# Memory tiles among the latents' tiles, and spatial mixing by pairs, in a two-layer encoder trunk on one core

## The chip, the cores and the metric

The kernel runs on one core of one Trainium2 chip. The metric is device time in microseconds. Three runs of the kernel before took 3511.54, 3511.73 and 3512.96 us; the median is 3511.73.

## The reference, cut to what matters

Two groups of tokens (2048 and 512) go through the same two layers; each group has 256 rows of memory. Layer 0 mixes by attention with low-rank latents (12 heads), layer 1 by spatial gating in chunks of 128 tokens; both have a memory cross-attention of 4 heads, a SiLU gate and an output projection.

```
h = rmsnorm(x, ln_g[i])
layer 0: q_lat, kv_lat, k_pe, q_mem, gate = split(h @ w_in_a)
         o_mix = mla_mixer(...)            # rmsnorm of latents, @ w_uq, @ w_ukv, rope, softmax
layer 1: uv, q_mem, gate = split(h @ w_in_b);  u, v = split(gelu(uv));  v = rmsnorm(v)
         mixed = einsum('gts,bcsgd->bctgd', w_s, chunks(v)) + b_s      # 8 groups of 96 columns
         o_mix = u * mixed
o_mem = memory_attention(q_mem, rmsnorm(mem, mem_norm_g[i]) @ w_mem_kv[i], ...)
x = x + (concat(o_mix, o_mem) * silu(gate)) @ w_out[i]
```

All of it is in fp32, and D_MODEL is 1024.

## The kernel before, in words

Tokens are cut into 20 tiles of 128 (TILES), the memory rows into 4 (MEM_TILES). An fp32 product is three matmuls of fp32r parts (`product`, L169): high by high, high by low, low by high. The program is a row of stages with a barrier between them: latents, heads, attention, gate_memory and gated_output of layer 0, spatial, gate_memory and gated_output of layer 1. Each engine has its own list of instructions, written out by hand in order, and waits for the others by semaphores; an engine that waits lets nothing behind it in its list pass.

`Plan` and `Weights` (L92 to L166) bring a stage's weights in row blocks: SP loads them into a few slots ahead (`load_ahead`), ACT rounds a block to its high part (`round_hi`, L155), DVE takes the low part (`take_lo`, L160), PE waits block by block (`ready`). A plan that is not `in_turn` takes its parts by turns (uq0, ukv0, uq1, ...). The slots of the next stage are loaded from SP once the last block of this one is split (`load_following`).

`NormTranspose` (L201) normalises and turns a tile: SP loads it, ACT squares and sums (L251), POOL takes the root (L262), DVE scales it by root and gain (`scale`, L270), PE turns it in two halves of four transposes (`turn`, L281), ACT rounds each half (`round_hi`, L291), DVE takes its low part (`take_lo`, L298), SP stores it to `hT` for gate_memory. In latents the two halves have a PSUM bank each, in spatial one bank serves both: a turn into a bank waits for the low part of the half that was in it. Latents and spatial both run it over 24 tiles, the 20 of tokens first and then the 4 of memory, each with its own layer's memory gain; the loop's middle is a loop on the device, its ends are unrolled (`run_tiles`, L189).

In latents a step of PE is: turn tile i+1 (both halves), products of tile i, turn of the normalised latents of tile i−1 (L376). In spatial it is: first half of the turn of tile i+1, products of tile i with the second half in their middle, turn of the mixed tile i−2 (L1989), mixing of tile i−1: 8 groups of three matmuls of 96 columns. The products of the next tile wait for gelu (L2021), which empties the one accumulator.

In gated_output (L1788) DVE multiplies a tile of mixer output by the gate (L1875 with the divisor of the softmax, layer 0 alone; L1879), ACT rounds the product (L1862), DVE takes its low part (L1884), PE multiplies by w_out, DVE adds x (L1892). The first tile goes through before the 8 weight blocks, all others after them. SP's order is: first tile, remaining weight blocks, second tile, x, next stage's weights, and then a tile in each step (L1815).

Of the kernel before, what the change touches and what calls it, by code (L numbers as in the profile page):

```python
# [200 lines left out]
class NormTranspose:  # L201
# [3 lines left out]
    N = TILES + MEM_TILES  # L205

    def __init__(self, s, K, rows_of, g_x, g_mem, hT, banks, used):

        self.K, self.rows_of, self.g_x, self.g_mem, self.hT = K, rows_of, g_x, g_mem, hT
        self.banks, self.used = banks, used  # L210
        self.x = s.sb("n_x", [P, 2, D])
        self.xs = s.sb("n_xs", [P, 2, D])
        self.junk = s.sb("n_junk", [P, D])
        self.ms, self.mse, self.rstd = (s.sb(n, [P, 2]) for n in ("n_ms", "n_mse", "n_rstd"))
        self.gx = s.sb("n_gx", [P, D])
        self.gm = s.sb("n_gm", [P, D])
        self.h = s.sb("n_h", [P, 2, 2, D], F32R)
# [5 lines left out]
        self.stored = [s.sem(f"n_stored{u}") for u in range(2)]  # L223

    def load_gains(self, sp):
        sp.dma_start(self.gx[:], self.g_x.broadcast_to([P, D])).then_inc(self.g_in, 16)
        sp.dma_start(self.gm[:], self.g_mem.broadcast_to([P, D])).then_inc(self.g_in, 16)

    def load(self, sp, t):
        if t.within(self.N):  # L230
            after(sp, self.xs_in, t.n - 1)
            sp.dma_start(self.x[:, t.slot, :], self.rows_of(t.n)).then_inc(self.x_in[t.slot], 16)

    def store(self, sp, t):
        if t.within(self.N):
            sp.wait_ge(self.lo_in, t.n * 2 + 2)
            sp.dma_start(self.hT[bass.ds(t.n, 1)].rearrange("o p a n -> (o p) a n"),
                         f32(self.h[:, t.slot])).then_inc(self.stored[t.slot], 16)

    def all_stored(self, sp):  # L240
        for u in range(2):
            sp.wait_ge(self.stored[u], 16 * self.N // 2)

    def square(self, act, t, other=None, behind=0):

        if t.within(self.N):
            act.wait_ge(self.x_in[t.slot], t.half * 16 + 16)
            after(act, self.sq, t.n)
            if other:
                after(act, other, min(t.n + 1 - behind, TILES) if t.known else t.n + (1 - behind))  # L250
            act.activation(self.junk[:], self.x[:, t.slot, :], ACT.Square, scale=float(D) ** -0.5,  # L251
                           accum_out=self.ms[:, t.slot:t.slot + 1]).then_inc(self.sq, 1)

    def root(self, pool, t):
        if t.within(self.N):
            u = slice(t.slot, t.slot + 1)
            pool.wait_ge(self.sq, t.n + 1)
            after(pool, self.xs_in, t.n - 1)
            pool.tensor_tensor(self.mse[:, u], self.ms[:, u], self.K.eps[:, 0:1],
                               ALU.add).then_inc(self.eps_in, 1)  # L260
            pool.wait_ge(self.eps_in, t.n + 1)
            pool.tensor_tensor(self.rstd[:, u], self.mse[:, u], self.K.mhalf[:, 0:1],  # L262
                               ALU.pow).then_inc(self.rstd_in, 1)

    def scale(self, dve, t):
        if t.within(self.N):
            g = self.gm if t.known and t.n >= TILES else self.gx
            dve.wait_ge(self.rstd_in, t.n + 1)
            after(dve, self.turned, (t.n - 1) * 2)
            dve.scalar_tensor_tensor(self.xs[:, t.slot, :], self.x[:, t.slot, :],  # L270
                                     self.rstd[:, t.slot:t.slot + 1], g[:], ALU.mult,
                                     ALU.mult).then_inc(self.xs_in, 1)

    def turn(self, pe, t, half):
        if t.within(self.N):
            if half == 0:
                pe.wait_ge(self.xs_in, t.n + 1)
            after(pe, self.lo_in, t.n * 2 + (half + 1 - self.banks))
            for k in range(KD // 2):
                kk = half * (KD // 2) + k  # L280
                m = pe.transpose(self.pt[half % self.banks][:, k * P:(k + 1) * P],  # L281
                                 self.xs[:, t.slot, kk * P:(kk + 1) * P], self.K.ident[:])
            m.then_inc(self.turned, 1)

    def round_hi(self, act, t, half):
        if t.within(self.N):
            act.wait_ge(self.turned, t.n * 2 + (half + 1))
            if half == 0:
                after(act, self.stored[t.slot], t.half * 16)
                after(act, self.used, min(t.n - 1, TILES) if t.known else t.n - 1)  # L290
            act.copy(self.h[:, t.slot, 0, half * BLK:(half + 1) * BLK],  # L291
                     self.pt[half % self.banks][:]).then_inc(self.hi_in, 1)

    def take_lo(self, dve, t, half):
        if t.within(self.N):
            hs = slice(half * BLK, (half + 1) * BLK)
            dve.wait_ge(self.hi_in, t.n * 2 + (half + 1))
            dve.tensor_tensor(self.h[:, t.slot, 1, hs], self.pt[half % self.banks][:],  # L298
                              f32(self.h[:, t.slot, 0, hs]), ALU.subtract).then_inc(self.lo_in, 1)

    def ready(self, pe, t):

        pe.wait_ge(self.lo_in, t.n * 2 + 2)
# [3 lines left out]
def latents(nc, K, A, plan, following, rows_of, hT, latT, kpe_all):  # L307
# [4 lines left out]
    with Space(nc, "lat") as s:  # L312
# [13 lines left out]
        norm = NormTranspose(s, K, rows_of, A["ln_g"][0:1, :], A["mem_norm_g"][0:1, :], hT, 2, mm)  # L326
        with nc.Block() as block:

            @block.sync
            def _(sp):  # L330
                norm.load(sp, Tile(0, 0))
                norm.load_gains(sp)
                norm.load(sp, Tile(0, 1))
                plan.load_ahead(sp)
                sp.dma_start(g[:], A["g_lat"].broadcast_to([P, QL + KVL])).then_inc(g_in, 16)
                norm.load(sp, Tile(0, 2))
                norm.load(sp, Tile(0, 3))
                norm.store(sp, Tile(0, 0))
                w.load(sp)

                def step(j, u):
                    norm.load(sp, Tile(j, u, 4))
                    norm.store(sp, Tile(j, u, 1))
                    t = Tile(j, u, -1)
                    if t.within(TILES):
                        sp.wait_ge(lo_in, t.n + 1)
                        sp.dma_start(latT[bass.ds(t.n, 1)].rearrange("o p a n -> (o p) a n"),
                                     f32(st[:, t.slot])).then_inc(stored[t.slot], 16)

                run_tiles(sp, 3, step)  # L350
# [5 lines left out]
            def _(pe):  # L356
                def products(t):
                    norm.ready(pe, t)
                    after(pe, normed, t.n - 1)
                    after(pe, kpe_in, t.n - 1)  # L360
                    a = acc[t.slot]
                    for k in range(KD):
                        if t.known and t.n == 0:
                            w.ready(pe, "wkv", k)
                        hh, hl = (norm.h[:, t.slot, n, k * P:(k + 1) * P] for n in range(2))
# [6 lines left out]
                def turn(t):  # L372
                    pe.wait_ge(normed, t.n + 1)
                    after(pe, lo_in, t.n)
                    for k in range(LATK):
                        m = pe.transpose(pt[:, k * P:(k + 1) * P], ln[:, t.slot, k * P:(k + 1) * P],  # L376
                                         K.ident[:])
                    m.then_inc(turned, 1)

                norm.turn(pe, Tile(0, 0), 0)  # L380
                norm.turn(pe, Tile(0, 0), 1)

                def step(j, u):
# [4 lines left out]
                    if Tile(j, u, -1).within(TILES):  # L388
                        turn(Tile(j, u, -1))

                run_tiles(pe, 3, step)

            @block.scalar
            def _(act):
                norm.square(act, Tile(0, 0))
                norm.square(act, Tile(0, 1))
                norm.round_hi(act, Tile(0, 0), 0)
                norm.round_hi(act, Tile(0, 0), 1)
                w.round_hi(act)

                def square(t):
                    a = acc[t.slot]
                    act.wait_ge(mm, t.n + 1)
# [1836 lines left out]
```

## Time and profile before

| | us |
|---|---|
| median of three runs | 3511.73 |
| the profiled execution | 3515.25 |
| its span in the trace | 3513.4 |
| PE busy | 3294.5 (94%) |
| DVE busy | 2004.9 (57%) |
| ACT busy | 1686.0 (48%) |
| POOL busy | 1375.8 (39%) |

By the first instruction of the stage that follows, the stages lie at 0 to 214 us (latents), to 525 (heads), to 1734 (attention), to 2143 (gate_memory, layer 0), to 2395 (gated_output), to 2868 (spatial), to 3277 (gate_memory, layer 1) and to 3513 (gated_output). PE is the busiest engine in every one, and its busy share is lowest where stages meet. Times in rows are counted from the span's start.

### The profile page before, as it was taken

What the parts mean: (1) busy time and instruction counts of PE and PEld (TensorE: products, weight loads), DVE (VectorE), ACT (ScalarE), POOL (GpSimd) and SP (SyncE); (2) the same over time, 40 slices, a digit from 0 to 9 for tenths busy, and PEclk for the clock granted to TensorE, in tenths of its full rate; (3) what the DMA queues carried; (4) which work ended last, traced back from release to release, by engine and by line L of the source; (5) the groups of instructions that cost most, each with busy time, mean ns of one, the idle gap of its engine ahead of it and who ended that gap; (6) DMA issues with size and microseconds to landing.
All of it is one profiled execution on the core that took longest, in us unless ns stands there. A gap on an engine that the chain in (4) does not pass through costs nothing. (4 is left out here: it accounts for less than half of the span.)

```text
span 3513.4 us, 47934 instructions
## 1 busy us (share of the span) xinstructions
PE 3294.5 (94%) x17708; PEld 2786.2 (79%) x17708; DVE 2004.9 (57%) x2897; ACT 1686.0 (48%) x2412; POOL 1375.8 (39%) x914
## 2 busy tenths in 40 slices
PE   8969969999999999999799996996999979999899
PEld 7968847777777777777589996885888869999787
DVE  4447768888888888888543333443333343333432
ACT  4446637777777777777644443002222234444300
POOL 1147738888888888888600000000000010000000
PEclk9979979999999999999999998998999979999999
DMA  7769982222222122221233225885222253222565
GB/s 282 257 235 306 311 238 58 67 64 67 62 67 48 40 64 67 64 67 26 99 141 108 82 91 156 224 231 188 86 94 91 98 201 123 97 86 83 153 194 160
DMA packets 380403, 454.50 MB, mean 129 GB/s; under 512 B 51512, under 2 KB 317112, under 8 KB 365616
## 3 DMA queue, kind: packets, MB, share of 16 engines
q1 hardware_dynamic: 380208, 451.91, 42.1%
q8 instruction: 122, 2.00, 0.2%
q14 instruction: 73, 0.60, 0.1%
HBM read 262.07 MB, written 189.64 MB: 129 GB/s over the span
## 5 line engine op out<-in xcount | busy, mean ns | idle before, releaser
L1241 POOL TENSOR_TENSOR at_acc<-at_acc,at_ph 128x1024 f32<-128x1024 f32 x288 | 690.9, 2399 | 76.5 <-ACT at_ph L1167 55.5
L1167 ACT ACTIVATE at_ph<-at_sc 128x1024 fp32r<-128x1024 f32 x408 | 418.6, 1026 | 324.3 <-PE at_sc L1087 324.3
L1275 DVE TENSOR_TENSOR at_pl<-at_sc,at_ph 128x1024 fp32r<-128x1024 f32 x408 | 498.5, 1222 | 129.7 <-ACT at_sc L1168 129.3
L1261 DVE TENSOR_REDUCE at_mx<-at_mxp 128x1 f32<-128x512 f32 x816 | 521.6, 680 | 24.4 <-PE at_mxp L1098 24.0
L1168 ACT ACTIVATE at_sc<-at_sc 128x1024 f32<-128x1024 f32 x408 | 415.6, 1019 | 0.0
L171 PE MATMUL gm_gate<-gm_h,gm_g_hi 128*128 128x256 f32 x1280 | 366.9, 287 | 0.0
L172 PE MATMUL gm_gate<-gm_h,gm_g_hi 128*128 128x256 f32 x1280 | 362.1, 283 | 0.0
L173 PE MATMUL gm_gate<-gm_h,gm_g_lo 128*128 128x256 f32 x1280 | 361.9, 283 | 0.0
L1083 PE MATMUL at_sc<-at_qt,at_kt 97*128 97x512 f32 x816 | 330.7, 405 | 3.6 <-DVE at_pl L1275 1.6
L1085 PE MATMUL at_sc<-at_qt,at_kt 96*128 96x512 f32 x816 | 325.1, 398 | 0.0
L1112 PE MATMUL at_o_hi<-at_ph,at_v 128*128 128x512 f32 x816 | 322.1, 395 | 2.1 <-DVE at_half L1280 2.1
L1087 PE MATMUL at_sc<-at_qt,at_kt 96*128 96x512 f32 x816 | 322.7, 395 | 0.0
L1114 PE MATMUL at_o_lo<-at_pl,at_v 128*97 128x512 f32 x816 | 321.4, 394 | 0.0
L1098 PE MATMUL at_mxp<-at_kt,at_qt 96*128 96x512 f32 x816 | 275.7, 410 | 24.5 <-DMA at_kt<-kT 19.7
L1582 POOL TENSOR_TENSOR gm_rstd<-gm_mean,all_mhalf 128x4 f32<-128x4 f32 x40 | 40.3, 1008 | 645.1 <-DVE gm_mean L1727 645.1
L171 PE MATMUL ou_acc<-ou_o_hi,ou_og 128*128 128x512 f32 x640 | 252.6, 395 | 40.8 <-DVE ou_o_lo L160 33.0
L172 PE MATMUL ou_acc<-ou_o_lo,ou_og 128*128 128x512 f32 x640 | 251.9, 394 | 0.0
L173 PE MATMUL ou_acc<-ou_o_hi,ou_og 128*128 128x512 f32 x640 | 251.5, 393 | 0.0
L172 PEld LDWEIGHTS gm_gate<-gm_h,gm_g_hi 128*128 128x128 f32 x1280 | 245.5, 192 | 0.9
L171 PEld LDWEIGHTS gm_gate<-gm_h,gm_g_hi 128*128 128x128 f32 x1280 | 245.4, 192 | 0.9
L173 PEld LDWEIGHTS gm_gate<-gm_h,gm_g_lo 128*128 128x128 f32 x1280 | 245.3, 192 | 0.0
L1098 PEld LDWEIGHTS at_mxp<-at_kt,at_qt 96*128 96x128 f32 x816 | 155.8, 191 | 90.6 <-DVE at_mx L1261 33.2
(245 smaller groups left out, 7237.1 us busy)
## 6 DMA issues: line engine op xcount, KB each, us to landing
gm_h<-hT SPq DMA_DIRECT2D x48, 1024.0 KB, 7.2
hT<-lat_n_h SPq DMA_DIRECT2D x24, 1024.0 KB, 6.2
hT<-sg_n_h SPq DMA_DIRECT2D x24, 1024.0 KB, 3.8
qT<-hd_stq SPq DMA_DIRECT2D x60, 384.0 KB, 6.3
kT<-hd_stk SPq DMA_DIRECT2D x120, 192.0 KB, 3.6
at_qt<-qT SPq DMA_DIRECT2D x60, 384.0 KB, 3.6
at_kt<-kT SPq DMA_DIRECT2D x24, 960.0 KB, 9.9
sgT<-gm_sg SPq DMA_DIRECT2D x80, 256.0 KB, 2.1
```

Of the source, the lines that this page charges most:

```text
L171: pe.matmul(out, a_hi, w_hi, start=first, stop=False)
L172: pe.matmul(out, a_hi, w_lo, start=False, stop=False)
L173: return pe.matmul(out, a_lo, w_hi, start=False, stop=last)
L1083: pe.matmul(sc[g][:, b, :], kt[:, c.kv, 0, ks], qt[:, c.quad, 0, :], start=True, stop=False)
L1085: pe.matmul(sc[g][:, b, :], kt[0:QK, c.kv, 0, ks], qt[0:QK, c.quad, 1, :], start=False, stop=False)
L1087: m = pe.matmul(sc[g][:, b, :], kt[0:QK, c.kv, 1, ks], qt[0:QK, c.quad, 0, :], start=False, stop=True)
L1098: pe.matmul(mxp[n % 2][:], qt[0:QK, c.quad, 0, qn * P:(qn + 1) * P], kt[0:QK, c.kv, 0, kb * BLK:(kb + 1) * BLK], start=True, stop=True).th ...
L1167: act.activation(ph[:, g], sc[g % 2][:], ACT.Exp, scale=SCALE).then_inc(p_hi, 1)
L1168: act.activation(sc[g % 2][:], sc[g % 2][:], ACT.Exp, scale=SCALE).then_inc(p_in, 1)
L1241: pool.tensor_tensor(acc[:, c.slot, :], f32(ph[:, (g - 1) % 4]).rearrange("p b n -> p (b n)") if t == 1 else acc[:, c.slot, :], now, ALU.a ...
L1261: dve.tensor_reduce(mx[:, n:n + 1], mxp[n % 2][:], AX.X, ALU.max).then_inc(mx_in, 1)
L1275: dve.tensor_tensor(pl[:, g], sc[g % 2][:], f32(ph[:, g]), ALU.subtract).then_inc(p_lo, 1)
```

## The change

`NormTranspose` takes a list of tiles in the order in which they run, and each tile's gain. In latents the list has 28 entries: after the token tiles 3, 5, 7, 9, 11, 13, 15 and 17 comes a memory tile, first the four with layer 0's gain, then the same four with layer 1's; `hT` has 8 memory rows for them, and gate_memory reads those of its layer. There are three slots for a turned tile, before two. Spatial has token tiles alone, one gain, two slots. All loops of both stages are unrolled. In spatial the mixing takes two tiles at once, 24 matmuls of 192 columns for a pair: its first half in the middle of an even tile's products, the second half behind them; the two turns of a mixed pair lie in the same places of the odd tile. Gelu is two instructions of 768 columns.

The plans of heads and spatial are `in_turn`, so uq's blocks come before ukv's and w_s last. In the first tiles' rounding, spatial puts the first half of the second tile behind four weight blocks, and gated_output puts the second tile's product behind four weight blocks, its low part behind all eight.

```diff
+    def between(self, a, b):
+        first = self.at[a] + 1 if a >= 0 else 0
+        return range(first, self.at[b] + 1 if b in self.at else self.N) if a < TILES - 1 else ()
...
@@ latents, PE
-                    norm.turn(pe, Tile(j, u, 1), 0)
-                    norm.turn(pe, Tile(j, u, 1), 1)
-                    if Tile(j, u).within(TILES):
-                        products(Tile(j, u))
+                    for n in norm.between(i, i + 1):
+                        for half in range(2):
+                            norm.turn(pe, n, half)
+                    if here(i):
+                        products(i)
...
@@ latents, DVE
+                    ahead = list(norm.between(i + 1, i + 2))
+                    for n in norm.between(i, i + 1):
+                        norm.take_lo(dve, n, 0)
+                        if ahead:
+                            norm.scale(dve, ahead.pop(0))
+                        norm.take_lo(dve, n, 1)
+                    for n in ahead:
+                        norm.scale(dve, n)
...
@@ gated_output, ACT and DVE
-                w.round_hi(act)
-                for i in range(1, TILES):
+                w.round_hi(act, 0, 4)
+                round_og(1)
+                w.round_hi(act, 4)
+                for i in range(2, TILES):
...
-                w.take_lo(dve)
-                for i in range(TILES):
+                w.take_lo(dve, 0, 4)
+                gated(1)
+                w.take_lo(dve, 4)
+                low(1)
+                add(0)
+                for i in range(1, TILES):
...
@@ spatial, PE
+                            m = product(pe, mix[:, q // 2, (q % 2) * 2 * SGD:(q % 2 + 1) * 2 * SGD],
+                                        w.hi["ws"][:, 0, ws], w.lo["ws"][:, 0, ws],
+                                        v_hi[:, n].rearrange("p t d -> p (t d)"),
+                                        v_lo[:, n].rearrange("p t d -> p (t d)"), True, True)
...
+                def behind(i, half):
+                    if i % 2 == 0:
+                        mixing(i // 2 - 1, half)
+                    else:
+                        turn(i - 3 + half)
...
+                            if k == KD // 2:
+                                if here(i + 1):
+                                    norm.turn(pe, i + 1, 1)
+                                behind(i, 0)
...
@@ rows of NormTranspose
+            order.append((i, tile_of(x, i), 0))
+            m = (i - 3) // 2
+            if with_memory and i % 2 == 1 and 0 <= m < 2 * MEM_TILES:
+                order.append((TILES + m, tile_of(A["mem"], m % MEM_TILES), 1 + m // MEM_TILES))
```

On PE in latents, from the turn of the second tile's latents (lat_pt, L376) to the first matmul of the fourth tile's products, before:

```order
L376 MATMUL lat_pt<-all_ident,lat_ln 128x128 [waits lat_lo,lat_normed]
L376 MATMUL lat_pt<-all_ident,lat_ln 128x128 x4
L281 MATMUL lat_n_pt<-all_ident,lat_n_xs 128x128 [waits lat_n_lo_in,lat_n_xs_in]
L281 MATMUL lat_n_pt<-all_ident,lat_n_xs 128x128 x3
L281 MATMUL lat_n_pt<-all_ident,lat_n_xs 128x128 [waits lat_n_lo_in]
L281 MATMUL lat_n_pt<-all_ident,lat_n_xs 128x128 x3
L171 MATMUL lat_acc<-lat_wq_hi,lat_n_h 128x384 [waits lat_kpe,lat_normed,lat_n_lo_in]
```

And the same place in the changed kernel:

```order
L391 MATMUL lat_pt<-all_ident,lat_ln 128x128 [waits lat_lo,lat_normed]
L391 MATMUL lat_pt<-all_ident,lat_ln 128x128 x4
L284 MATMUL lat_n_pt<-all_ident,lat_n_xs 128x128 [waits lat_n_lo_in,lat_n_xs_in]
L284 MATMUL lat_n_pt<-all_ident,lat_n_xs 128x128 x3
L284 MATMUL lat_n_pt<-all_ident,lat_n_xs 128x128 [waits lat_n_lo_in]
L284 MATMUL lat_n_pt<-all_ident,lat_n_xs 128x128 x3
L284 MATMUL lat_n_pt<-all_ident,lat_n_xs 128x128 [waits lat_n_lo_in,lat_n_xs_in]
L284 MATMUL lat_n_pt<-all_ident,lat_n_xs 128x128 x3
L284 MATMUL lat_n_pt<-all_ident,lat_n_xs 128x128 [waits lat_n_lo_in]
L284 MATMUL lat_n_pt<-all_ident,lat_n_xs 128x128 x3
L171 MATMUL lat_acc<-lat_wq_hi,lat_n_h 128x384 [waits lat_kpe,lat_normed,lat_n_lo_in]
```

A second turn of eight transposes, with waits for low parts (lat_n_lo_in) of its own, has come ahead of the products.

On DVE in the same step of the changed kernel, from the first low part (L300) to the low part of the latents' turn (L486):

```order
L300 TENSOR_TENSOR lat_n_h<-lat_n_pt,lat_n_h 128x512 [waits lat_n_hi_in]
L275 SCALAR_TENSOR_TENSOR lat_n_xs<-lat_n_x,lat_n_rstd,lat_n_g 128x1024 [waits lat_n_turned,lat_n_rstd_in]
L300 TENSOR_TENSOR lat_n_h<-lat_n_pt,lat_n_h 128x512 [waits lat_n_hi_in] x3
L479 SCALAR_TENSOR_TENSOR lat_ln<-lat_acc,lat_rstd,lat_g 128x384 [waits lat_turned,lat_kpe,lat_rstd]
L481 SCALAR_TENSOR_TENSOR lat_ln<-lat_acc,lat_rstd,lat_g 128x256
L486 TENSOR_TENSOR lat_st<-lat_pt,lat_st 128x640 [waits lat_hi]
```

There were two low parts with the scale of a later tile between them; there are four now, and the scale is still behind the first.

On DVE at the start of gated_output of layer 0, before (ou_o_lo are the low parts of the weight blocks, ou_full the gated tile, ou_og its parts):

```order
L1875 TENSOR_TENSOR ou_o<-ou_o,ou_r 128x768
L1879 TENSOR_TENSOR ou_full<-ou_o,ou_sg 128x1024
L1884 TENSOR_TENSOR ou_og<-ou_full,ou_og 128x1024
L160 TENSOR_TENSOR ou_o_lo<-all_w_raw,ou_o_hi 128x1024 x8
L1875 TENSOR_TENSOR ou_o<-ou_o,ou_r 128x768
L1879 TENSOR_TENSOR ou_full<-ou_o,ou_sg 128x1024
L1884 TENSOR_TENSOR ou_og<-ou_full,ou_og 128x1024
L1892 TENSOR_TENSOR ou_y<-ou_acc,ou_x 128x1024
```

And there in the changed kernel:

```order
L1899 TENSOR_TENSOR ou_o<-ou_o,ou_r 128x768
L1903 TENSOR_TENSOR ou_full<-ou_o,ou_sg 128x1024
L1908 TENSOR_TENSOR ou_og<-ou_full,ou_og 128x1024
L160 TENSOR_TENSOR ou_o_lo<-all_w_raw,ou_o_hi 128x1024 x4
L1899 TENSOR_TENSOR ou_o<-ou_o,ou_r 128x768
L1903 TENSOR_TENSOR ou_full<-ou_o,ou_sg 128x1024
L160 TENSOR_TENSOR ou_o_lo<-all_w_raw,ou_o_hi 128x1024 x4
L1908 TENSOR_TENSOR ou_og<-ou_full,ou_og 128x1024
L1916 TENSOR_TENSOR ou_y<-ou_acc,ou_x 128x1024
```

The second tile's two products have moved to the middle of the eight weight blocks.

## Rows read from the trace of the kernel before

**Rows 1.** Stretch of latents, us: PE, PEld, DVE, ACT, POOL busy, clock, DMA, GB/s:

```profile
100.00:200.00 100.00, 97.46 (x683) 97.25 (x682) 47.77 (x71) 43.13 (x120) 19.66 (x48) 1.00 0.73 256
```

**Rows 2.** Timeline, latents step: start, us, engine, line, operation, tile, count [idle <-releaser]:

```profile
99.83 1.04 PE L281 MATMUL lat_n_pt<-all_ident,lat_n_xs 128*128 128x128 f32 x8
100.62 0.42 PE L171 MATMUL lat_acc<-lat_wq_hi,lat_n_h 128*128 128x384 f32 x1
...
103.43 0.68 DVE L298 TENSOR_TENSOR lat_n_h<-lat_n_pt,lat_n_h 128x512 fp32r<-128x512 f32 x1
...
105.22 0.68 DVE L298 TENSOR_TENSOR lat_n_h<-lat_n_pt,lat_n_h 128x512 fp32r<-128x512 f32 x1
```

**Rows 3.** Timeline of gated_output, layer 0, start:

```profile
2157.37 8.03 DVE L160 TENSOR_TENSOR ou_o_lo<-all_w_raw,ou_o_hi 128x1024 fp32r<-128x1024 f32 x7
...
2171.19 0.45 SPq L1815 DMA_DIRECT2D ou_o<-omix  x1
2171.45 0.96 DVE L1875 TENSOR_TENSOR ou_o<-ou_o,ou_r 128x768 f32<-128x768 f32 x1 [4.53 <-DMA ou_r<-inv_s]
...
2176.05 0.77 PE L171 MATMUL ou_acc<-ou_o_hi,ou_og 128*128 128x512 f32 x1 [4.41 <-DVE ou_og L1884]
...
2187.53 0.96 DVE L1875 TENSOR_TENSOR ou_o<-ou_o,ou_r 128x768 f32<-128x768 f32 x1 [10.40 <-DMA ou_r<-inv_s]
...
2192.14 0.50 PE L171 MATMUL ou_acc<-ou_o_hi,ou_og 128*128 128x512 f32 x1 [3.29 <-DVE ou_og L1884]
```

**Rows 4.** Busy time of PE in that start: us, PE busy (count), granted clock, DMA, GB/s:

```profile
2176.05:2179.40 3.35, 3.35 (x8) 0.51 1.01 407
```

**Rows 5.** Timeline, start of latents:

```profile
9.47 1.28 DVE L270 SCALAR_TENSOR_TENSOR lat_n_xs<-lat_n_x,lat_n_rstd,lat_n_gx 128x1024 f32<-128x1024 f32 x1 [7.48 <-DMA lat_n_gm<-in_mem_norm_g]
```

**Rows 6.** Timeline, end of latents and start of heads:

```profile
195.43 0.71 PE L376 MATMUL lat_pt<-all_ident,lat_ln 128*128 128x128 f32 x5
...
202.55 0.33 SPq L347 DMA_DIRECT2D latT<-lat_st  x1
...
213.97 1.15 ACT L155 CAST hd_uq_hi<-all_w_raw 128x1152 fp32r<-128x1152 f32 x1 [6.42 <-PEq L61]
```

**Rows 7.** Timeline, heads' first roots:

```profile
241.04 2.29 POOL L752 TENSOR_TENSOR hd_rstd<-hd_mean,all_mhalf 128x12 f32<-128x12 f32 x1 [1.86 <-DVE hd_mean L837]
```

**Rows 8.** Timeline of gated_output, layer 1, start:

```profile
3295.42 0.39 PE L171 MATMUL ou_acc<-ou_o_hi,ou_og 128*128 128x512 f32 x1
...
3296.10 0.39 PE L171 MATMUL ou_acc<-ou_o_hi,ou_og 128*128 128x512 f32 x1
...
3297.47 1.23 DVE L1879 TENSOR_TENSOR ou_full<-ou_o,ou_sg 128x1024 f32<-128x1024 f32 x1 [1.25 <-DMA ou_sg<-sgT]
```

**Rows 9.** Timeline, start of spatial:

```profile
2429.85 1.11 PE L281 MATMUL sg_n_pt<-all_ident,sg_n_xs 128*128 128x128 f32 x4 [8.66 <-DVE sg_n_h L298]
...
2441.54 1.45 ACT L2021 ACTIVATE sg_uv<-sg_acc 128x1536 f32<-128x1536 f32 x1 [8.65 <-PE sg_acc L173]
```

**Rows 10.** Timeline of PE in one spatial step, and two matmuls of gate_memory:

```profile
2606.59 0.82 PE L1989 MATMUL sg_pt<-all_ident,sg_o 128*128 128x128 f32 x6
2607.16 0.29 PE L171 MATMUL sg_mix<-sg_v_hi,sg_ws_hi 128*128 128x96 f32 x1
...
2609.86 0.64 PE L281 MATMUL sg_n_pt<-all_ident,sg_n_xs 128*128 128x128 f32 x4
2610.25 0.47 PE L171 MATMUL sg_acc<-sg_uv_hi,sg_n_h 128*128 128x512 f32 x1
...
3269.25 0.28 PE L1541 MATMUL gm_ot<-gm_p_hi,gm_mv 128*128 128x256 f32 x1
3269.37 0.28 PE L1542 MATMUL gm_ot<-gm_p_lo,gm_mv 128*128 128x256 f32 x1
```

**Rows 11.** Timeline, end of spatial:

```profile
2837.29 0.82 PE L1989 MATMUL sg_pt<-all_ident,sg_o 128*128 128x128 f32 x6
...
2868.25 3.88 ACT L155 CAST gm_kv_hi<-all_w_raw 128x1024 fp32r<-128x1024 f32 x4 [5.62 <-PEq L61]
```

More of the change, by code:

```diff
@@ L234, in store @@
[L234 to L238, printed above, removed]
-    def all_stored(self, sp):
[L241 to L252, printed above, removed]
@@ L265, in scale @@
[L265 to L283, printed above, removed]
@@ L285, in round_hi @@
[L285 to L299, printed above, removed]
@@ new lines, in load_gains, with load, store @@
+    def load_gains(self, sp):
+        for tile, rows in zip(self.g, self.gains):
+            sp.dma_start(tile[:], rows.broadcast_to([P, D])).then_inc(self.g_in, 16)
+    def load(self, sp, n):
+        after(sp, self.xs_in, n - 1)
+        sp.dma_start(self.x[:, n % 2, :], self.order[n][1]).then_inc(self.x_in[n % 2], 16)
+    def store(self, sp, n):
+        u = n % self.slots
+        sp.wait_ge(self.lo_in, n * 2 + 2)
+        sp.dma_start(self.hT[self.order[n][0]], f32(self.h[:, u])).then_inc(self.stored[u], 16)
@@ new lines, in all_stored, with square @@
+    def all_stored(self, sp):
+        for u in range(self.slots):
+            sp.wait_ge(self.stored[u], 16 * len(range(u, self.N, self.slots)))
+    def square(self, act, n):
+        act.wait_ge(self.x_in[n % 2], (n // 2) * 16 + 16)
+        after(act, self.sq, n)
+        if self.lean:
+            after(act, self.turned, (n - 1) * 2)
+        out = self.xs[:, n % 2, :] if self.lean else self.junk[:]
+        act.activation(out, self.x[:, n % 2, :], ACT.Square, scale=float(D) ** -0.5,
+                       accum_out=self.ms[:, n % 2:n % 2 + 1]).then_inc(self.sq, 1)
@@ new lines, in root, with scale @@
+    def root(self, pool, n):
+        u = slice(n % 2, n % 2 + 1)
+        pool.wait_ge(self.sq, n + 1)
+        after(pool, self.xs_in, n - 1)
+        pool.tensor_tensor(self.mse[:, u], self.ms[:, u], self.K.eps[:, 0:1],
+                           ALU.add).then_inc(self.eps_in, 1)
+        pool.wait_ge(self.eps_in, n + 1)
+        pool.tensor_tensor(self.rstd[:, u], self.mse[:, u], self.K.mhalf[:, 0:1],
+                           ALU.pow).then_inc(self.rstd_in, 1)
+    def scale(self, dve, n):
+        dve.wait_ge(self.rstd_in, n + 1)
+        after(dve, self.turned, (n - 1) * 2)
+        dve.scalar_tensor_tensor(self.xs[:, n % 2, :], self.x[:, n % 2, :], self.rstd[:, n % 2:n % 2 + 1],
+                                 self.g[self.order[n][2]][:], ALU.mult, ALU.mult).then_inc(self.xs_in, 1)
@@ new lines, in turn, with round_hi @@
+    def turn(self, pe, n, half):
+        if half == 0:
+            pe.wait_ge(self.xs_in, n + 1)
+        after(pe, self.lo_in, n * 2 + (half + 1 - self.banks))
+        for k in range(KD // 2):
+            kk = half * (KD // 2) + k
+            m = pe.transpose(self.pt[half % self.banks][:, k * P:(k + 1) * P],
+                             self.xs[:, n % 2, kk * P:(kk + 1) * P], self.K.ident[:])
+        m.then_inc(self.turned, 1)
+    def round_hi(self, act, n, half):
+        act.wait_ge(self.turned, n * 2 + (half + 1))
+        u = n % self.slots
+        if half == 0:
+            after(act, self.stored[u], (n // self.slots) * 16)
+            after(act, self.used, self.products_before(n - self.slots + 1))
+        act.copy(self.h[:, u, 0, half * BLK:(half + 1) * BLK], self.pt[half % self.banks][:]).then_inc(self.hi_in, 1)
@@ L311, in latents @@
+def latents(nc, K, A, plan, following, order, gains, hT, latT, kpe_all):
     QW, KW = QL, KVL + RP
@@ L325, in latents, with here, steps @@
         stored = [s.sem(f"stored{u}") for u in range(2)]
-        norm = NormTranspose(s, K, rows_of, A["ln_g"][0:1, :], A["mem_norm_g"][0:1, :], hT, 2, mm)
+        norm = NormTranspose(s, K, order, gains, hT, 2, mm)
+        def here(i):
+            return 0 <= i < TILES
+        def steps(eng, step):
+            for i in range(TILES + 1):
+                step(i)
         with nc.Block() as block:
@@ L393, in _, with step @@
+                def step(i):
+                    for n in norm.between(i, i + 1):
+                        for half in range(2):
+                            norm.turn(pe, n, half)
+                    if here(i):
+                        products(i)
+                    if here(i - 1):
+                        turn(i - 1)
+                steps(pe, step)
             @block.scalar
             def _(act):
-                norm.square(act, Tile(0, 0))
-                norm.square(act, Tile(0, 1))
@@ L426, in _, with round_hi, step @@
-                run_tiles(act, 3, step)
+                                   accum_out=ms[:, i % 2, 1:2]).then_inc(sq, 1)
+                    act.copy(kpe_all[:, i, :], a[:, 1, KVL:KW]).then_inc(kpe_in, 1)
+                def round_hi(i):
+                    act.wait_ge(turned, i + 1)
+                    after(act, stored[i % 2], (i // 2) * 16)
+                    act.copy(st[:, i % 2, 0, :], pt[:, 0:QL + KVL]).then_inc(hi_in, 1)
+                def step(i):
+                    for n in norm.between(i + 1, i + 2):
+                        norm.square(act, n)
+                    for n in norm.between(i, i + 1):
+                        for half in range(2):
+                            norm.round_hi(act, n, half)
+                    if here(i):
+                        square(i)
+                    if here(i - 1):
+                        round_hi(i - 1)
@@ L439, in step @@
+                def step(i):
+                    for n in norm.between(i + 1, i + 2):
+                        norm.root(pool, n)
+                    if here(i):
+                        u = i % 2
+                        pool.wait_ge(sq, i * 2 + 2)
+                        after(pool, normed, i - 1)
                         pool.tensor_tensor(mse[:, u, :], ms[:, u, :], K.eps[:, 0:2],
                                            ALU.add).then_inc(eps_in, 1)
-                        pool.wait_ge(eps_in, t.n + 1)
+                        pool.wait_ge(eps_in, i + 1)
@@ L485, in heads @@
+                steps(dve, step)
 def heads(nc, K, A, plan, following, latT, kpe_all, qT, kT, vS):
@@ L1927, in spatial, with tiles, here @@
                                "o_in", "turned", "copied"))
-        norm = NormTranspose(s, K, rows_of, A["ln_g"][1:2, :], A["mem_norm_g"][1:2, :], hT, 1, mm)
+        norm = NormTranspose(s, K, order, gains, hT, 1, mm, lean=True)
         out = [s.sem(f"out{u}") for u in range(2)]
+        DRAIN = 2
+        PAIRS = TILES // 2
+        def tiles(eng, step):
+            for n in range(TILES + DRAIN):
+                step(n)
+        def here(n):
+            return 0 <= n < TILES
         with nc.Block() as block:
@@ new lines, in turn @@
+                def turn(i):
+                    if here(i):
+                        pe.wait_ge(o_in, (i // 2 + 1) * SGG)
+                        after(pe, copied, i)
+                        for k in range(MIX // P):
+                            m = pe.transpose(pt[:, k * P:(k + 1) * P], uo[:, i % 4, k * P:(k + 1) * P], K.ident[:])
+                        m.then_inc(turned, 1)
+                def behind(i, half):
[3 more added lines that the diff above has]
+                        turn(i - 3 + half)
@@ L1974, in step @@
+                norm.turn(pe, 0, 0)
+                norm.turn(pe, 0, 1)
+                def step(i):
+                    if here(i + 1):
+                        norm.turn(pe, i + 1, 0)
+                    if here(i):
+                        norm.ready(pe, i)
+                        after(pe, gelu, 2 * i)
                         for k in range(KD):
                             if k == KD // 2:
-                                norm.turn(pe, Tile(j, u, 1), 1)
-                            if isinstance(i, int) and i == 0:
+                                if here(i + 1):
+                                    norm.turn(pe, i + 1, 1)
+                                behind(i, 0)
+                            if i == 0:
@@ new lines, in copy, with step @@
+                def copy(i):
+                    if here(i):
+                        act.wait_ge(turned, i + 1)
+                        after(act, out[i % 2], (i // 2) * 16)
+                        act.copy(st[:, i % 2, :], pt[:, 0:MIX]).then_inc(copied, 1)
+                def step(i):
+                    if here(i + 2):
+                        norm.square(act, i + 2)
+                    if here(i + 1):
+                        if i > 0:
+                            norm.round_hi(act, i + 1, 0)
+                        norm.round_hi(act, i + 1, 1)
+                    if i % 2 == 1:
+                        copy(i - 3)
+                    if here(i):
+                        gelus(i)
+                    if i % 2 == 1:
+                        copy(i - 2)
@@ L2096, in build @@
+                tiles(dve, step)
 def build(nc, A):
```

455 lines of the change are left out of this document (206 added, 249 removed).

## The prediction

> **What bounds the kernel now.** I read four views. The busy table by slices shows TensorE busy 94% of the span and no slice under six tenths, so a gap on PE in a stage that it fills is paid in full, and other engines matter where PE waits for them. The busy time by stretch shows how full latents is: from 100 to 200 us PE works 97.46 of 100 us, at the full of its two clock levels (2.4 GHz) [rows 1]. The timelines of the stages' seams then show where PE does wait: the start of both gated_output stages, of spatial and its drain, and the drain of latents [rows 3, 6, 8, 9, 11]. Last, one step of latents and one of spatial, instruction by instruction, because the change rewrites these loops [rows 2, 10].
>
> The sum is made against the profiled execution, 3515.25 us (span 3513.4); the runs' median is 3511.73, 3.5 lower, and I take the difference over to that.
>
> **Latents: eight memory tiles in the loop (+63).** Today a step turns one tile (eight transposes), and its products start 0.79 later (99.83, 100.62) [rows 2]; they need only the tile turned in the step before, so ACT's rounding and DVE's low parts of the tile just turned lie beside them. DVE's two low parts come 3.60 and 5.39 us after the turn began, each 0.68 long, so they end at 4.28 and 6.07 [rows 2].
>
> In eight steps of the new order two tiles are turned, one behind the other, ahead of the products. The two PSUM banks hold one tile, so the second tile's first half waits for the memory tile's first low part, and its second half for the second, which stands behind a scale on DVE. PE takes its queue in order; behind these waits stand the products, which need neither. The second half is released at 6.07, takes 0.06 to start and 0.77 for four transposes (twice the 0.39 between the turn and the first product of rows 10, for a clock at its lower level), so products start at 6.9, not 0.79: +6.1 a step.
>
> PE stands idle in it for 4.28 − 0.79 = 3.5 us, then, past four more transposes, for about 1.0. After 4.41 us idle in gated_output PE had a granted clock of 0.51, the lower level (1.2 GHz), for the 3.35 us shown [rows 3, 4], in which it did 8 matmuls where 3.35 / 0.2267 = 15 go at the upper level (0.2267 from rows 8, three matmuls in 0.68). That is 1.6 us lost, and I take 1.8 with a tail that fades: 8 × (6.1 + 1.8) = 63. Lower bound, with these four transposes in 0.39, a release 0.03 sooner and no clock loss: 8 × 5.7 = 46. Upper, if a memory tile's load also lands late by one transfer's jitter of about 1 us: 69 to 71.
>
> **Latents' ends (+1.3, −7.6).** DVE's first scale waits 7.48 for the second gain [rows 5]; a third broadcast of the same size goes into the same queue ahead of it. Its 128 × 1024 floats are 0.52 MB, 1.3 us at the 407 GB/s of rows 4: I take that, between 0.4 (most of it beside the loads there now) and 2.0 (the 256 GB/s of rows 1). At the end, four memory tiles go after the last products today: the last turn of latents is at 195.43, its store 202.55, the next stage's first cast 213.97 [rows 6], 18.5 after. Without them the end is the store (7.1 after the turn) and the barrier and first cast; I take 11.7, hence −6.8, and −0.8 for one turn gone from the last step: −7.6 (−6 to −9).
>
> **Heads (−1.9).** POOL waits 1.86 for DVE's mean in the first root [rows 7]; with the query weights rounded first, queries start earlier and this wait goes; what is late next is POOL itself, with tables to make. From 0, if POOL binds at once, to −3.2, if PE's whole start moves.
>
> **gated_output, layer 0 (+13.5).** DVE now takes weights 0 to 3, then the product of the second tile, then weights 4 to 7. Weights cost 8.03 / 7 = 1.15 each; the fourth is through by about 2162, but the second tile's data are there only at 2171.45 (DVE stood idle 4.53 for them) [rows 3]. So weights 4 to 7 stand behind a DMA wait that they used to pass. The chain from there: 0.96, then 1.23 (rows 8's operation), end 2173.65; ACT rounds the tile, then weight 4, about 1 each (a cast of that size is 3.88 / 4 in rows 11); DVE's low part 1.15: 2177. PE has 24 matmuls of the first tile left, 24 × 0.2267 = 5.4, and 1.9 for the clock after the wait: 2184.5, where the second tile began at 2176.05 before.
>
> The loads then carry it on. SP loads the next stage's weights only after the last low part, now at 2177 + 3 × 1.15 = 2180.5. Today the row of seven ends at 2165.4 and the eighth follows some 1.5 later; the third tile's load, behind those issues, is at 2171.19, 4.3 after it. So it goes to 2184.8. It lands 2187.53 − 2171.19 = 16.3 later, and PE starts 4.61 after that: 2205.7, where it was 2192.14 [rows 3]. +13.5; 10 if the load lands faster in a queue less full, 16 if the clock falls again.
>
> **gated_output, layer 1 (+8.2).** The same wait, with no divisor: the second tile is there at 3297.47 [rows 8], the chain of 1.23 + 1 + 1 + 1.15 gives 3302.0, and the half tile (5.4 and 1.9) ends at 3309.4, against 3301.2 before: 3295.42 is the first of its matmuls, 24 later is 3300.9, and a hand-over. 7 to 9.
>
> **Spatial (−11.5, −13.8, −7).** Start: PE waits 8.66 for DVE between the halves of the second tile [rows 9], since the low part stands behind the weights; after four weight steps it is out of the way: −8.66, 1.9 for the clock that such a wait costs, 0.9 for one gain less to load: −11.5 (−9 to −13).
>
> Steps: from the turn of the mixed tile to the next products PE takes 3.66 today (2606.59, 2610.25), 24 matmuls of 96 columns in it at (2609.86 − 2607.16) / 24 = 0.1125 [rows 10]. The change makes 24 of 192 columns for two tiles. No row has 192; 256 columns take 0.12 [rows 10], so I take 0.117, and the pair of bounds is 0.1125 (free) and 0.225 (twice). Per pair that is 2.8 in place of 5.4. The mixing and the turns move into the products, whose time grows by them, and what is left between products is bound by gelu, 1.45 [rows 9] with 0.4 to pass it on. A pair of steps: before 2 × 3.66 = 7.32; after 2 × 1.9 between, 1.4 (half the mixing) and 0.57 (a turn, 2606.59 to 2607.16) within, and 0.17 for gelu's second instruction of each tile (an estimate), 5.94: −1.38 a pair, −13.8 over ten. From −18, if the passing on costs nothing (10 × 0.4), to +8, if 192 columns cost twice 96 (24 × 0.108 = 2.6 a pair, 0.4 of it beside gelu: +22).
>
> End: the last turn of today's full loop is 31.0 before the next stage's cast [rows 11]; without four memory tiles I take 24: −7 (−5 to −9).
>
> At this point a rule is weighed. The matmuls of 96 columns come every 0.1125 us and those of 256 every 0.12 [rows 10], so columns are nearly free here. The Trainium skill (TensorE: Matmul & The Clock Gate, Back-to-back issue gap) gives an isolated gap that grows with the columns, which by its formula would be about 42 ns for 96 and 82 for 192, so the pairing would save nothing on matmuls. The trace does not agree with it: 0.1125 is far above 42 ns and 256 columns cost hardly more. By the rule the steps would come out near the +8 bound.
>
> **Sum.** 63 + 1.3 − 7.6 − 1.9 + 13.5 + 8.2 − 11.5 − 13.8 − 7 = +44: 3515.25 + 44 = 3559 for a profiled execution, 3556 for the median.
>
> **Rivals.** *No clock loss.* The two idle times of a memory step have transposes between them, which speaks for it; against it, after only 3.29 idle the first matmul at 2192.14 took 0.50, where 0.39 is usual [rows 3, 8]. If the clock stays, 8 × 1.8 = 14 go: 3541. Chance 0.2.
>
> *The waits of the memory steps are hidden, and the kernel gets faster.* If ACT and DVE did the memory tile's parts in the time that PE needs anyway, a memory turn would cost its 0.79 and eight of them 6.3, in place of 63: 3499. For it: DVE is busy 48% and ACT 43% of latents [rows 1]. Against: their order, since ACT's rounding in this step comes behind the last products' squares. It decides from a memory step of under 2.4 us, where the sum falls below zero. Chance 0.12.
>
> *192 columns cost twice 96.* Price +22: 3578. For it: the columns are doubled; against: rows 10. The Trainium skill's rule above makes it so. Chance 0.07.
>
> *The reordering in gated_output costs nothing*, since the second tile's data come earlier than today (SP issues nothing new ahead of them, which speaks against): −21.7, 3534. Chance 0.09.
>
> **Numbers.** The forecast, 3556, has 0.52. Its own range, from the bounds of the terms, is 3536 to 3574. The range of 8 in 10 goes to 3518 below, halfway to the hidden-waits case, which it leaves out with 0.12, and to 3578 above. A difference under 0.2% (7 us) can't be told from no change. Faster, 0.12, is the hidden waits; same 0.04, between that and gated_output free with no clock loss; slower 0.84.
>
> **What would show it.** In latents, eight gaps of 3.5 and 1.0 us on PE, within a double turn, ended by DVE's low part (L300), with 0.5 granted after them; a step of some 16.8 where a plain one has 8.9 (48 + 8 + 5 instructions a step, 683 in 100 us [rows 1]). In gated_output of layer 0, DVE idle in the middle of the weights until the divisor lands, and SP's loads for the third tile near 2185 by the clock of before. In spatial, gaps of 1.9 between products and none of 8.66 at the start. I am wrong if a memory step lasts under 11.3 us, if heads' first cast comes before 240 us (270.7 by the sum), or if mixing's matmuls come 0.2 apart.

## The result, and the profile after

The changed kernel takes 3548.98 us (median of four runs, 3548.01 to 3552.2) against 3511.64 for the kernel before (median of four): ratio 1.0109, 95% interval 1.0096 to 1.0121, so it is slower by 37 us. 3556 was forecast. The profiled execution has a span of 3550.4, 37.0 above the one before.

By the same seams in both traces (a stage's first cast of weights, attention's first matmul, spatial's first turn, the end) the difference lies so, in us:

| stage | before | after | difference | forecast |
|---|---|---|---|---|
| latents | 213.97 | 268.42 | +54.4 | +56.7 |
| heads | 293.31 | 287.49 | −5.8 | −1.9 |
| attention, gate_memory 0 | 1648.82 | 1649.22 | +0.4 | 0 |
| gated_output 0 | 246.38 | 256.39 | +10.0 | +13.5 |
| spatial | 465.77 | 432.93 | −32.8 | −32.3 |
| gate_memory 1 | 416.79 | 418.78 | +2.0 | 0 |
| gated_output 1 | 228.36 | 237.17 | +8.8 | +8.2 |

Attention's first matmul stands at 507.28 in the kernel before; the 525 given above as the end of heads is the first of its score products (524.91), which come later.

One memory step of latents in the timeline of the changed kernel; it answers to [rows 2]:

```profile
100.61 1.04 PE L284 MATMUL lat_n_pt<-all_ident,lat_n_xs 128*128 128x128 f32 x8
...
103.96 0.68 DVE L300 TENSOR_TENSOR lat_n_h<-lat_n_pt,lat_n_h 128x512 fp32r<-128x512 f32 x1
...
104.56 1.27 DVE L275 SCALAR_TENSOR_TENSOR lat_n_xs<-lat_n_x,lat_n_rstd,lat_n_g 128x1024 f32<-128x1024 f32 x1
...
104.78 0.63 PE L284 MATMUL lat_n_pt<-all_ident,lat_n_xs 128*128 128x128 f32 x4 [3.13 <-DVE lat_n_h L300]
...
105.75 1.28 DVE L300 TENSOR_TENSOR lat_n_h<-lat_n_pt,lat_n_h 128x512 fp32r<-128x512 f32 x2
...
106.48 1.12 PE L284 MATMUL lat_n_pt<-all_ident,lat_n_xs 128*128 128x128 f32 x4 [1.07 <-DVE lat_n_h L300]
...
107.25 0.67 PE L171 MATMUL lat_acc<-lat_wq_hi,lat_n_h 128*128 128x384 f32 x1
...
115.66 0.71 PE L391 MATMUL lat_pt<-all_ident,lat_ln 128*128 128x128 f32 x5
...
116.21 1.04 PE L284 MATMUL lat_n_pt<-all_ident,lat_n_xs 128*128 128x128 f32 x8
```

The products start 6.64 after the step's first turn (100.61, 107.25), and PE is idle in two places, each ended by a low part of the memory tile on DVE. The step lasts 15.6, where plain ones last 8.74. The clock, in two stretches behind such waits (us, PE busy and count, granted clock, DMA, GB/s):

```profile
106.48:110.00 3.52, 3.52 (x15) 0.58 0.97 348
130.82:135.00 4.18, 4.18 (x16) 0.50 1.00 370
```

It is the lower level, 1.2 GHz, in most of the first stretch and all of the second. The eight steps last 15.6 to 17.6 (the first is the longest: its wait is 4.17, not 3.13); the fifteen from the first to the last memory step take 192.1 (49.73 to 241.84), seven of them plain: 192.1 − 15 × 8.74 = 61.0 more, 7.6 a step. The stage's first scale, which answers to [rows 5], and its end, the first cast of heads:

```profile
11.86 1.28 DVE L275 SCALAR_TENSOR_TENSOR lat_n_xs<-lat_n_x,lat_n_rstd,lat_n_g 128x1024 f32<-128x1024 f32 x1 [9.88 <-DMA lat_n_g<-in_mem_norm_g]
...
268.42 3.26 ACT L155 CAST hd_uq_hi<-all_w_raw 128x1152 fp32r<-128x1152 f32 x3 [4.94 <-PEq L61]
```

The start of gated_output in layer 0, which answers to [rows 3], in the timeline of the changed kernel:

```profile
2206.40 4.63 DVE L160 TENSOR_TENSOR ou_o_lo<-all_w_raw,ou_o_hi 128x1024 fp32r<-128x1024 f32 x4
...
2221.60 0.96 DVE L1899 TENSOR_TENSOR ou_o<-ou_o,ou_r 128x768 f32<-128x768 f32 x1 [10.58 <-DMA ou_r<-inv_s]
...
2225.88 4.63 DVE L160 TENSOR_TENSOR ou_o_lo<-all_w_raw,ou_o_hi 128x1024 fp32r<-128x1024 f32 x4 [2.06 <-ACT ou_o_hi L155]
...
2227.16 0.80 PE L171 MATMUL ou_acc<-ou_o_hi,ou_og 128*128 128x512 f32 x1 [11.65 <-DVE ou_o_lo L160]
...
2232.66 0.45 SPq L1837 DMA_DIRECT2D ou_o<-omix  x1
...
2246.43 0.96 DVE L1899 TENSOR_TENSOR ou_o<-ou_o,ou_r 128x768 f32<-128x768 f32 x1 [9.75 <-DMA ou_r<-inv_s]
...
2251.04 0.79 PE L171 MATMUL ou_acc<-ou_o_hi,ou_og 128*128 128x512 f32 x1 [4.75 <-DVE ou_og L1908]
```

DVE waits 10.58 for the divisor with four weight blocks behind it, and PE waits 11.65 for the fifth block. In layer 1 PE's wait at the same place is 6.42:

```profile
3330.60 0.79 PE L171 MATMUL ou_acc<-ou_o_hi,ou_og 128*128 128x512 f32 x1 [6.42 <-DVE ou_o_lo L160]
```

Spatial: the start [rows 9], a pair of steps [rows 10] and the end [rows 11] in the timeline of the changed kernel:

```profile
2489.98 0.63 PE L284 MATMUL sg_n_pt<-all_ident,sg_n_xs 128*128 128x128 f32 x4 [0.57 <-DVE sg_n_h L300]
...
2491.10 0.47 PE L171 MATMUL sg_acc<-sg_uv_hi,sg_n_h 128*128 128x512 f32 x1 [0.50 <-ACT sg_v L2078]
...
2640.18 0.27 PE L172 MATMUL sg_mix<-sg_v_lo,sg_ws_hi 128*128 128x192 f32 x1
2640.29 0.28 PE L173 MATMUL sg_mix<-sg_v_hi,sg_ws_lo 128*128 128x192 f32 x1
...
2669.64 0.82 PE L2025 MATMUL sg_pt<-all_ident,sg_uo 128*128 128x128 f32 x6
...
2671.49 0.47 PE L171 MATMUL sg_acc<-sg_uv_hi,sg_n_h 128*128 128x512 f32 x1 [0.60 <-ACT sg_v L2078]
...
2870.72 0.82 PE L2025 MATMUL sg_pt<-all_ident,sg_uo 128*128 128x128 f32 x6
...
2894.45 1.99 ACT L155 CAST gm_kv_hi<-all_w_raw 128x1024 fp32r<-128x1024 f32 x2 [3.87 <-PEq L61]
```

The wait of 8.66 is gone, matmuls of 192 columns come every 0.11, turn to products takes 1.85 (2669.64, 2671.49) where it took 3.66, and the end is 23.7 long, no longer 31.0. No run undoes these parts of spatial one by one; how they share the gain is read from the two traces alone.

### The profile page after: what moved, and what is told of

It reads as the page before. It is cut to its first block and busy times, and to the rows that moved or that the text cites. A ratio compares the mean times of both kernels' runs of the same rounds, so it can differ in the third digit from the quotient of the medians.

```text
span 3550.4 us, 46723 instructions
## 1 busy us (share of the span) xinstructions
PE 3295.0 (93%) x17468; PEld 2782.3 (78%) x17468; DVE 1995.1 (56%) x2817; ACT 1688.0 (48%) x2432; POOL 1404.6 (40%) x914
## 5 line engine op out<-in xcount | busy, mean ns | idle before, releaser
L1884 ACT CAST ou_og<-ou_full 128x1024 fp32r<-128x1024 f32 x40 | 42.0, 1049 | 410.0 <-DVE ou_full L1903 410.0
```

## The experiments

**The order in latents.** In the changed kernel the token tile of a memory step is turned within the products:

```diff
                     for k in range(KD):
+                        if late is not None and k in (KD // 2, KD // 2 + 1):
+                            norm.turn(pe, late, k - KD // 2)
...
-                    for n in norm.between(i, i + 1):
+                    ahead = list(norm.between(i, i + 1))
+                    for n in ahead[:1]:
                         for half in range(2):
                             norm.turn(pe, n, half)
                     if here(i):
-                        products(i)
+                        products(i, ahead[1] if len(ahead) > 1 else None)
```

> The changed kernel, with one edit in latents: in the eight memory steps the token tile's two half turns stand in the middle of the products (after the fourth and fifth weight block), no longer ahead of them. Theory (the loss is the wait for the memory tile's low parts with the products queued behind it): a memory step falls from about 16.2 us to 8.7 + 0.8 = 9.5, eight of them save 53, about 3495 us, below the kernel before. Rival A (the memory tiles' work on ACT, DVE and the DMA queues loads latents, wherever PE's turn stands): steps stay above 12, 3515 or more. Rival B (the token tile's low parts now come too late for the next products): the step after a memory step grows by 2 to 4 and half of the gain is given back, about 3520.

3498.21, ratio to the kernel before 0.9952 (0.9940 to 0.9965). A memory step in its timeline:

```profile
123.52 0.71 PE L393 MATMUL lat_pt<-all_ident,lat_ln 128*128 128x128 f32 x5
...
124.06 1.04 PE L284 MATMUL lat_n_pt<-all_ident,lat_n_xs 128*128 128x128 f32 x8
...
128.60 0.60 PE L284 MATMUL lat_n_pt<-all_ident,lat_n_xs 128*128 128x128 f32 x4
...
129.94 0.65 PE L284 MATMUL lat_n_pt<-all_ident,lat_n_xs 128*128 128x128 f32 x4
...
133.19 0.71 PE L393 MATMUL lat_pt<-all_ident,lat_ln 128*128 128x128 f32 x5
...
215.51 3.26 ACT L155 CAST hd_uq_hi<-all_w_raw 128x1152 fp32r<-128x1152 f32 x3 [4.95 <-PEq L61]
```

The step lasts 9.67 and no turn in it waits. The same holds for six of the other seven; the first lasts 10.66, with waits of 0.47 and 0.16 at the two half turns. The clock is 1.00 throughout it (124.06 to 133.74), so the edit takes away the waits and what they cost in clock together. Heads begins at 215.51, not 268.42. ACT, DVE and the DMA queues do the same work as in the changed kernel, so rival A falls; the next products wait for nothing and the plain steps still last 8.74, so rival B does. The first theory stands.

**The clock in these waits.** PE is given work that is not used:

```diff
+                            if n in ahead[1:]:
+                                after(pe, normed, i - 1)
+                                after(pe, kpe_in, i - 1)
+                                for _ in range((32, 11)[half]):
+                                    pe.transpose(acc[i % 2][:, 0, 0:P], K.ident[:], K.ident[:])
                             norm.turn(pe, n, half)
```

> The changed kernel with PE kept at work in the two waits of each memory step: 32 and 11 transposes of the identity into the accumulator that the next products overwrite, about 0.1 us each, 3.2 and 1.1 in all. They compute nothing that is used. Theory (beside the wait itself, each memory step pays 0.8 to 2.1 us because PE comes out of it at the lower clock): the steps fall from 15.6 to 17.0 to 14.9, eight save 11, about 3538, with the granted clock at 1.0 after the waits. Rival (the clock has no part in it): 3549, or some us more where the transposes overrun the wait.

3534.64, ratio 1.0058 (1.0045 to 1.0071). Timeline, with the first cast of heads, and busy time of a step (118.56 to 132.86, clock 1.00):

```profile
119.97 3.66 PE L405 MATMUL lat_acc<-all_ident 128*128 128x128 f32 x32
...
123.47 0.60 PE L284 MATMUL lat_n_pt<-all_ident,lat_n_xs 128*128 128x128 f32 x4
...
125.11 0.60 PE L284 MATMUL lat_n_pt<-all_ident,lat_n_xs 128*128 128x128 f32 x4
...
252.62 3.26 ACT L155 CAST hd_uq_hi<-all_w_raw 128x1152 fp32r<-128x1152 f32 x3 [4.93 <-PEq L61]
```

```profile
118.56:132.86 14.30, 14.30 (x114) 1.00 0.95 348
```

Heads begins at 252.62: 15.8 less, 2.0 a step, though the two half turns come no sooner: 4.37 and 6.01 after the step's first turn (119.10), in the changed kernel 4.17 and 5.87, so the added work even overruns the waits by 0.1 to 0.2. The theory holds and the size is larger than expected: the second half turn is faster too (0.60 at 125.11, in the changed kernel 1.12 at 106.48). In three more profiles with the latents of the changed kernel heads begins at 266.65 to 268.01, so 14.0 to 15.8 is what the clock costs here, 1.8 to 2.0 a step.

**gated_output's order undone.**

```diff
-                w.take_lo(dve, 0, 4)
-                gated(1)
-                w.take_lo(dve, 4)
-                low(1)
-                add(0)
-                for i in range(1, TILES):
+                w.take_lo(dve)
+                for i in range(TILES):
```

and ACT's order alike. 

> The changed kernel with ACT's and DVE's order at the start of both gated_output stages as it was: all eight weight blocks, then the second tile. Theory: the two stages give back 10.7 and 8.8 us, 19.5 in all, about 3529.5. Rival (the third tile's load would be late in any order, as spatial's weights are now loaded in another order): layer 0 stays as it is and only 8.8 come back, about 3540.

3529.77, ratio 1.0048 (1.0035 to 1.0061): 19 back by the medians, 21 by the ratios, as the theory has it. In its profile the two stages take 247.24 and 229.21, so layer 0 gives back 9.2 and layer 1 8.0; the rival falls.

**The third tile's load ahead of the next stage's weights.**

```diff
+                sp.wait_ge(mixed, 1)
+                load_o(2)
                 w.load_following(sp)
```

> The changed kernel with one edit in SP's order of gated_output: the third tile's load stands ahead of the next stage's weights. It tests the second half of the step for layer 0. Theory (the third tile is late because its load waits behind the next stage's weights, and these behind the last weight block's low part): the load is issued near 2216 us, not at 2232.66, the third tile follows the second without a wait, 5 to 7 us are saved in layer 0, nothing elsewhere, about 3544 beside 3550 for the changed kernel on this chip. Rival (the queue moves the four loads no sooner, since the transfers themselves take the time): nothing, 3550.

3544.67, ratio 1.0091 (1.0074 to 1.0108); the interval meets that of the changed kernel, so the time alone does not decide. The timeline does:

```profile
2220.04 1.01 SPq L1837 DMA_DIRECT2D ou_o<-omix  x1
...
2234.02 2.02 SPq L115 DMA_DIRECT2D all_w_raw<-in_w_in_b  x4
...
2240.41 0.95 DVE L1901 TENSOR_TENSOR ou_o<-ou_o,ou_r 128x768 f32<-128x768 f32 x1
```

The load is issued at 2220.04, before the next stage's weights (2234.02); DVE finds the tile there (no idle time in the row), and PE has no wait at the third tile. The stage takes 248.92, in the changed kernel 256.39: 7.5 less, with the second tile's order unchanged.

**The weights' order in heads undone** (`in_turn` taken from its plan). 

> The changed kernel with the plan of heads taken by turns again (uq0, ukv0, uq1, ...), the rest as changed. Heads was 5.8 us shorter than before. Theory 1 (the query weights first are all of it): 5 to 6 us slower, about 3554.5. Theory 2 (2 us from the start of the queries, as predicted; the rest is how a stage that its DMAs fill runs in one execution or another): 2 slower, about 3551. Rival: nothing, 3549.

3548.17, ratio 1.0095 (1.0080 to 1.0110), heads 287.30 against 287.49. The rival: nothing. The order of the weights is not what makes heads shorter. It does what was forecast for the first root [rows 7], which waits for nothing in the changed kernel and for 1.08 with the order undone, but the stage ends no sooner for it.

**The kernel before again, and with a longer hT.** 

> The kernel before, unchanged, for a second profile of it. From heads' first cast to attention's first matmul it took 293.3 us, and 285.7 to 289.6 in the changed kernel and four variants, the old order of the weights among them (287.3). Theory 1 (executions differ so much in a stage that its DMAs fill): 286 to 293 here. Theory 2 (the change does shorten heads by some 4): 293 again.

> The kernel before with the scratch hT made 28 tiles long as in the changed kernel (4 of them not used), which moves the scratch tensors behind it in memory. Theory (where the scratch tensors lie decides how fast heads' stores go): heads near 287 as in the changed kernel. Rival (the place does not matter): 293 as in the first profile, or what the second profile of the kernel before shows.

3514.39 and 3516.01 in one run each; heads 294.78 and 294.35. Neither the spread between these executions of that kernel nor the place of the scratch tensors explains 287.

**The kernel before, unrolled.**

```diff
-    for n in range(2 * peel):
-        step(n // 2, n % 2)
-    with eng.Fori(peel, PT_TILES // 2) as j:
-        for u in range(2):
-            step(j, u)
-    for n in range(PT_TILES, TILES + drain):
+    for n in range(TILES + drain):
         step(n // 2, n % 2)
```

> The kernel before with the loops of latents and spatial unrolled and nothing else, the part of the change that the prediction did not price. Heads, which comes between them and whose code is the same, took 293.3, 294.8 and 294.4 us in three profiles of the kernel before (one with the longer hT) and 285.7 to 290.6 in seven of the changed kernel and its variants, one of them with the old order of the weights. Theory (the unrolled stages around it make heads shorter): heads 286 to 290 here, the whole 4 to 7 us faster than the kernel before. Rival (it is the stage's own weights or what latents leaves behind): heads 293 to 295, the whole within 2 us of the kernel before.

3511.5, ratio 0.9997 (0.9988 to 1.0006). Unrolling by itself is worth nothing: the rival has the whole time. Heads took 289.39 in its one profile, within the theory's 286 to 290, and attention 1229.80 where it had taken 1226.50, so most of it was lost again at once. That points to the unrolled stages around heads, but one profile does not show it; what shortens heads stays open.

**The three edits together** (turn within the products, gated_output's old order, the third load first). 

> The changed kernel with three edits: the token tile's turn within the products in latents, the old order at the start of gated_output, and the third tile's load ahead of the next stage's weights. If the parts add: 53 and 21 us less than the changed kernel from the first two as measured, and 3 to 5 more from the third (in the old order the third tile's wait was 3.29 with a slow clock after it): about 3473, 1.1% under the kernel before. Rival (one of them only gives back what another takes): 3480 to 3490.

3477.12, ratio 0.9906 (0.9889 to 0.9922). This version beats both kernels. The time lies between the theory and the rival, and the interval reaches both; the stages decide. Latents take 215.18, as with the first edit alone (215.51); gated_output of layer 0 takes 243.54, 3.7 less than with the old order alone, as forecast for the third edit, and of layer 1 229.34. Together that is 73.9 less than in the changed kernel, and the span is 75.9 shorter: the parts add.

## Why the prediction was right

- **Memory steps, +63:** 61.0. The mechanism is the one forecast: products that need neither low part stand behind them on PE. The runs split it: 6.1 a step was forecast for the wait, 0.4 of it for four transposes at the lower clock, and 1.8 for the clock behind it. With PE kept busy a step measures 14.30 − 8.74 = 5.6 more, so 5.7 and 2.2 were forecast and 5.6 and 2.0 measured.
- **Latents' ends, +1.3 and −7.6:** +2.4 (the first scale starts at 11.86, not at 9.47 [rows 5]) and −8.9. The third gain cost more than its bytes at 407 GB/s; the upper bound of 2.0 was too low. At the end the prediction misread its rows: the turn at 195.43 [rows 6] is the last but one, and the store at 202.55 belongs to the last, at 199.54. The 11.7 that it took from there is 10.5 in the changed kernel (257.90 to 268.42); that it came so near is in part luck.
- **gated_output, +13.5 and +8.2:** +10.0 and +8.8. In layer 0 the term was mis-sized where the third tile's load lands: it took 16.3 in the row of before and 13.8 here (2232.66 to 2246.43); the issue came where the steps put it (2233.8 by the sum and the stages' shift). Why it landed sooner is not shown. The prediction's lower end, 10, had this case.
- **Spatial, −11.5, −13.8, −7:** −11.1, −14.5, −7.2. About 0.7 that spatial saves with one gain less to load lies ahead of its first turn (PE waits 11.83 there, 12.56 before), where the table counts it to gated_output; set right, spatial's start is −11.8 and gated_output of layer 0 +10.7. The 24 us for the end were taken without a working. That 256 columns cost hardly more than 96 in rows of before decided for 192: 0.112 apart. The prediction set against it the isolated gap by columns of the Trainium skill (TensorE: Matmul & The Clock Gate, Back-to-back issue gap). In that section the Trainium skill itself says that the formula under-counts for few columns in a stream of weight loads and matmuls, and gives 81 ns for 128 columns and 131 ns for 512 there. So the formula was the wrong one to hold against the pairing. The trace agrees with neither throughout: it has 0.112 us at 192 columns, where the formula gives 82 ns (an estimate), and 0.2267 us at 512 [rows 8], where the figure for a stream is 131 ns.
- **Heads, −1.9:** −5.8, and the step named is wrong: the first root's wait goes, but the queries' weights first do not shorten the stage (287.30 with the old order). The cause of the 5.8 is not found.
- gate_memory of layer 1 took 2.0 more, which no step had. With the same code it takes 415.1 to 419.0 in the profiles of the variants, and 416.8 in three of the kernel before; 2.0 is no more than that spread.

The sum missed by 7: 2 in latents, 4 in heads, 3 in gated_output, less 2 in gate_memory of layer 1. The range of 3536 to 3574 is said to come from the bounds of the terms; simply added up, these give some 3523 to 3598, and how they were joined is not said. Of the rivals, no clock loss is excluded by the granted clock and by the run with PE kept busy, hidden waits by the step of 15.6 and more, dear columns by 0.112, and free gated_output by its 18.8.

## What to carry to other kernels

When extra work is put into a full loop, look at what stands behind it in the engine's queue: here the same tiles cost 7.6 us each with their waits ahead of the products and about 1 with the second turn in the middle of them. A short step that another engine does for a late tile should not stand ahead of steps whose inputs are there already, and what that engine's last step releases (here a queue of loads) moves with it.

## What had not been expected

Keeping PE at work through a wait of 3.1 and 1.1 us, on transposes that nobody uses, made the kernel 14 us faster (3548.98 to 3534.64; 14.0 to 15.8 by latents' end in the traces). And heads, a stage with unchanged steps but for the order of its weights, and with its DMA engines full (share 1.00 to 1.04 between 280 and 440 us of the kernel before), ran at 285.7 to 290.6 us in all profiles of the changed kernel and its variants and at 293.3 to 294.8 in those of the kernel before that were not unrolled. No run shows why.
